# Moving twelve products of a projection tile into the first attention units

## The diff under test

Tile 10 gets eight products in each of units 0, 1 and 2; tiles 11 to 14 get four in each of six units, from unit 3 on. So the tiles end in units 2, 8, 14, 20 and 26 instead of 5, 11, 17, 23 and 29, and everything that follows the end of a tile (the eviction, ScalarE's and VectorE's splits) stands three units sooner. The tiny product stays in unit 30, and the split of the second tile of `w_out` in unit 31.

```diff
-        PART = 6
         S_WIDE = 32
-
-        def chunk_of(u):
-
-            return Z2_AHEAD + u // PART
+        pieces = {u: (Z2_AHEAD, range(8 * u, 8 * u + 8)) for u in range(3)}
+        for u in range(3, 3 + 6 * (len(Z2_TILES) - Z2_AHEAD - 1)):
+            c, part = divmod(u - 3, 6)
+            pieces[u] = (Z2_AHEAD + 1 + c, range(4 * part, 4 * part + 4))
 
         def chunk_ends(u):
 
-            c = chunk_of(u) - 1
-            return c if u and u % PART == 0 and c < len(Z2_TILES) else None
+            c, done = pieces.get(u - 1, (None, range(0)))
+            return c if done.stop == 3 * KD else None
...
                     z2, mx = st.z2, st.mixer
-                    c, part = chunk_of(u), u % PART
-                    if c < len(Z2_TILES):
-                        if part == 0:
+                    if u in pieces:
+                        c, part = pieces[u]
+                        if part.start == 0:
                             pe.wait_ge(S["w_lo"], z2.chunk0 + c + 1)
-                            pe.wait_ge(S["z_taken"], z2.at("z_taken", max(c, Z2_AHEAD - 1) if c > Z2_AHEAD else Z2_AHEAD - 1))
-                        n = 3 * KD // PART
-                        mm = products(bank(0), c % 2, KD, hh_lat, hl_lat, T, part=range(part * n, (part + 1) * n))
-                        if part == PART - 1:
+                            pe.wait_ge(S["z_taken"], z2.at("z_taken", c if c > Z2_AHEAD else c - 1))
+                        mm = products(bank(0), c % 2, KD, hh_lat, hl_lat, T, part=part)
+                        if part.stop == 3 * KD:
                             mm.then_inc(S["chunk_done"], 1)
```

## The program it belongs to

```
x = x + 0.5 * swiglu(rmsnorm(x, ffn1_norm), ...)
h = rmsnorm(x, mix_norm)
z = h @ w_in                       # 1024 -> 1830 columns
ya = mla_mixer(...)                # 6 heads of 96, causal softmax attention
yb = pool_mixer(...)               # moving averages
yc = fox_mixer(...)                # 6 heads of 64, causal, with forget gates
x = x + concat(ya, yb, yc) @ w_out
x = x + 0.5 * swiglu(rmsnorm(x, ffn2_norm), ...)
```

## The kernel as it stood

| | us |
|---|---|
| median of 3 runs | 3466.71 |
| lowest and highest of them | 3464.25, 3468.79 |
| the profiled execution | 3462.9 |
| its span, first to last instruction | 3461.1 |
| the attention stage of block 2, first layer (first scores to the first product of `w_out`) | 1978.48 to 2091.60 |
| the same, second layer: first scores | 2928.97 |

### One profiled run, no edit

How to read it: one execution, slowest core, us unless ns; L and a number is a source line. 1 busy time by engine, 2 the same in 40 slices (tenths; PEclk the granted TensorE clock), 3 DMA queues, 4 the chain that set the end, 5 groups by cost and what they waited for, 6 DMA issues and landing times.

```text
span 3461.1 us, 47213 instructions
## 1 busy us (share of the span) xinstructions
PE 3385.7 (98%) x17172; PEld 2786.3 (81%) x17172; DVE 1838.8 (53%) x2785; ACT 1202.3 (35%) x1886; POOL 387.6 (11%) x415
## 2 busy tenths in 40 slices
PE   8999999999999999999999999999999999999998
PEld 5878888888877788888888777888888887778887
DVE  5777866455358444454345665434543456654343
ACT  4364322122157332233232464323332324633232
POOL 0023200000202200020001242000200012420001
PEclk9989999999999999999999999999999999999999
DMA  6311333334220133333333312333333333123332
GB/s 221 121 31 38 105 125 109 122 122 131 60 71 25 51 101 97 97 92 97 97 97 103 85 32 67 99 95 97 91 97 97 97 97 85 32 70 98 94 97 92
DMA packets 551253, 314.76 MB, mean 91 GB/s; under 512 B 31103, under 2 KB 524889, under 8 KB 551129
## 3 DMA queue, kind: packets, MB, share of 16 engines
q1 hardware_dynamic: 550608, 312.99, 30.3%
q10 hardware_dynamic: 520, 0.13, 0.0%
HBM read 310.98 MB, written 2.10 MB: 90 GB/s over the span
## 4 chain that ended last, share of the span: by engine, by line
PE 90%; DVE 5%; ACT 3%; issue 1%; POOL 1%; DMA 0%; SPq 0%; DVEq 0%; ACTq 0%; POOLq 0%
PE ps L880 26%; PE ps L882 25%; PE ps L884 25%; PE ps L1467 2%; PE ps L1434 2%; PE ps L1113 1%; DVE scr L2148 1%; PE ps L1400 1%; PE ps L976 1%; PE ps L975 1%; PE ps L974 1%; DVE nmax L2418 1%; ACT w_hi_sb L1501 1%; PE ps L1013 1%; DVE hl_lat L2136 1%
## 5 line engine op out<-in xcount | busy, mean ns | idle before, releaser
L1913 DVE TENSOR_TENSOR w_lo_sb<-w_raw,w_hi_sb 128x1024 fp32r<-128x1024 f32 (+1 forms) x460 | 588.7, 1280 | 1159.6 <-ACT w_hi_sb L1501 1158.0
L1501 ACT ACTIVATE w_hi_sb<-w_raw 128x1024 fp32r<-128x1024 f32 (+1 forms) x460 | 506.4, 1101 | 1308.0 <-PE ps L884 1279.5
L880 PE MATMUL ps<-hh_lat,w_lo_sb 128*128 128x512 f32 x1712 | 681.6, 398 | 11.9 <-DVE z L2018 6.1
L882 PE MATMUL ps<-hl_lat,w_hi_sb 128*128 128x512 f32 x1712 | 670.2, 391 | 0.0
L884 PE MATMUL ps<-hh_lat,w_hi_sb 128*128 128x512 f32 x1712 | 669.3, 391 | 0.0
L880 PEld LDWEIGHTS ps<-hh_lat,w_lo_sb 128*128 128x128 f32 x1712 | 323.0, 189 | 84.6 <-issue 11.2
L882 PEld LDWEIGHTS ps<-hl_lat,w_hi_sb 128*128 128x128 f32 x1712 | 323.1, 189 | 68.2 <-issue 4.3
L884 PEld LDWEIGHTS ps<-hh_lat,w_hi_sb 128*128 128x128 f32 x1712 | 322.4, 188 | 66.8
L880 PE MATMUL ps<-h2h,w_lo_sb 128*128 128x512 f32 x704 | 275.2, 391 | 1.9 <-DVE z L2387 1.5
L880 PE MATMUL ps<-m2h,w_lo_sb 128*128 128x512 f32 x704 | 273.9, 389 | 0.0
L884 PE MATMUL ps<-h2h,w_hi_sb 128*128 128x512 f32 x704 | 273.9, 389 | 0.0
(11 more groups left out here) (386 smaller groups left out, 5508.2 us busy)
## 6 DMA issues: line engine op xcount, KB each, us to landing
w_raw<-in_ffn_w_gu SPq DMA_DIRECT2D x176, 512.0 KB, 3.8
w_raw<-in_w_ff SPq DMA_DIRECT2D x128, 512.0 KB, 4.0
w_raw<-in_ffn_w_down SPq DMA_DIRECT2D x64, 704.0 KB, 4.5
z<-in_w_mod SPq DMA_DIRECT2D x64, 512.0 KB, 5.1
w_raw<-in_w_in SPq DMA_DIRECT2D x56, 512.0 KB, 3.9
w_raw<-in_w_out SPq DMA_DIRECT2D x32, 512.0 KB, 3.8
scr<-in_w_mod SPq DMA_DIRECT2D x16, 512.0 KB, 5.1
scr<-in_w_mod SPq DMA_DIRECT2D x2, 2048.0 KB, 14.6
```

The lines of the kernel that those rows point to most:

```text
L880: mm = nc.tensor.matmul(dst, wl, hi[:, k, 0:n], start=(k == 0), stop=False)
L882: mm = nc.tensor.matmul(dst, wh, lo[:, k, 0:n], start=False, stop=False)
L1501: nc.scalar.activation(w_hi_sb[:, slot, 0:width], w_raw[:, slot, 0:width], ACT.Copy).then_inc(S["w_hi"], 1)
L1913: nc.vector.tensor_tensor(w_lo_sb[:, slot, 0:width], w_raw[:, slot, 0:width], w_hi_sb[:, slot, 0:width].bitcast(F32), ALU.subtract).then_i ...
```

## Timing with the edit

New time over old: 1.002, so close to no change.

The changed kernel takes 3471.65 us (median of 20 runs, 3467.49 to 3473.59), the kernel before 3464.64 in the runs beside it (20, 3458.32 to 3469.29). The ratio is 1.002, 95% interval 1.0013 to 1.0026: slower by 4.5 to 9 us, right at the 0.2% that the prediction called no change. The forecast was 2.0 us slower, 3468.7, in a range of 3462 to 3474; it was counted from the median of three runs, 3466.71, which is 2.1 us above that of the twenty.

The account below looks back on a forecast made before the run. VectorE's order was taken to bound the stage's head, TensorE units 10 to 26, ScalarE the end after unit 30. Gains of 1.7 us against 3.7 of dips made it 2.0 us slower: 3464.9 profiled, 3.8 more as median, 3468.7; range 3462 to 3474.

Parts of the forecast that it names:

- to P_9, clock full after the change: Stage start to unit 9's products: 1.2 us gained in the first layer, 0.9 in the second.
- dips after unit 3: Slow clock after the wait at unit 3: one dip of 1.5 us in each layer.
- dips after unit 9: Slow clock after the wait at unit 9: as likely as not, so 0.75 us in each layer.
- dips that fall into waiting: Slow-clock time that falls into waiting itself: some 0.8 of the 4.5 us of dips.
- step 6: Slow clock after the waits at units 3 and 9: 4.5 us of dips in both layers, 3.7 net.
- Steps 1 and 2: Head: waits in units 2 to 4 go, 2.9 us; new wait of 2.8 to 3.1 before unit 3's products.
- Step 3: Units 3 to 9: new wait of about 2.2 us before unit 9's products; 1.2 and 0.9 ahead by layer.
- Step 4: Middle, units 15 and 21: evictions in odd units cost 0.3 us per layer for both; bounds 0 and 0.8.
- Step 5: Tail, units 27 to 29: losing 2.9 us of TensorE work gains only 0.1 us per layer.
- no dip: Rival: no slow clock follows the moved waits; 1.7 us faster, 3465.0 us; chance 0.12.
- the tail paying: Rival: units 27 to 29 gain up to 2.9 us more per layer; 3463 with dips, 3459.2 without; chance 0.08.
- long dips after both waits: Rival: 2.9 us lost to slow clock after units 3 and 9 in each layer; 3476.6 us; chance 0.12.

Follow-up runs that it names:

- Experiment 1: Changed kernel with VectorE's scan of the forget gates moved from unit 2 to unit 10; 3463.61 us, ratio 0.9991 to the kernel before.
- experiment 6: Changed kernel with 12 extra products that nobody reads in units 28 and 29; 3472.2 us, ratio 1.0024 to the kernel before.
- Experiment 4: Changed kernel with the first w_out tile's split put back to unit 30 (ScalarE) and 32 (VectorE); 3469.52 us, ratio 1.0007 to the kernel before.
- Experiment 7: Kernel before with only VectorE's scan of the forget gates moved from unit 2 to unit 10; 3463.64 us, ratio 1.0.
- experiment 3: Changed kernel with products that nobody reads filling the waits at units 3, 9 and 30; 3464.3 us, ratio 0.9996 to the kernel before.
- experiment 9: Kernel before with products that nobody reads filling its waits in units 2, 3 and 6; 3459.34 us, ratio 0.9987.
- experiment 8: Kernel before with tile 10 in six products in each of units 0 to 3, later tiles left from unit 6; 3456.0 us, ratio 0.9979.

## Review

### Why the prediction was right, and where its sizes were off

The range held, and the waits and dips that its steps name were seen. That the result lies within 3.0 us of the forecast is in part luck: the forecast was counted from a median that was 2.1 us high. Of the change itself 2.0 us were forecast and 7.0 measured, and counted from 3464.64 the same range would end at 3471.9, 0.3 us above the result. The change in the profiled stages, +5.0 us against the +2.0 of the sum, both layers together:

| term of the sum | predicted | measured | from |
|---|---|---|---|
| to P_9, clock full after the change | -2.1 | -2.25 | P_9 at 27.97 after P_0 without the dip; before 29.22 and 28.97 |
| units 9 to 26 | +0.6 | +1.0 | 0.5 per layer, dips taken out |
| the tail at full clock | -0.2 | 0.0 | last scores of unit 26 to the end: 40.39, before 40.37 |
| dips after unit 3 | +3.0 | +3.1 | 1.57 per layer |
| dips after unit 9 | +1.5 | +1.6 | none in the first layer, 1.56 in the second |
| dips that fall into waiting | -0.8 | 0 | see step 6 |
| dips in the tail | none | +1.5 | second layer only |

The row of the tail goes from the last scores of unit 26, and the second layer's first row from its P_0; in the kernel before these are

```profile
2051.23 0.22 PE L1418 MATMUL ps<-mask_r,ident_r 128*128 128x128 f32 x1
...
2929.77 0.44 PE L880 MATMUL ps<-hh_lat,w_lo_sb 128*128 128x512 f32 x1
```

*Steps 1 and 2* were right. P_3 came 11.33 us after P_0; the 1990.6 of the prediction is 11.33 after 1979.27. The wait was 3.40 where 2.8 to 3.1 were given, so TensorE stood there a little earlier than worked out. Experiment 1 shows that the scan is what delays it.

*Step 3* was right. From the maximum of unit 5 (1998.60) to P_9 (2010.06) are 11.46 us, given 11.4; the wait was 2.13, given 2.2.

*Step 4*: 0.25 and 0.17 us of waits, where 0.3 in all was given; 0.5 was lost from P_9 to unit 26. The rest was not traced.

*Step 5* was right in its result: the products that left the tail gave nothing, shown twice, by the equal stretch from unit 26 on and by experiment 6. The maximum of unit 30 came 0.97 us later than before, counted from that of unit 26, given 0.9. Experiment 4 adds what the step argued: the split in front of that maximum eats about 1.1 us per layer that would otherwise have been gained. Whether those come from the twelve products or from the eviction that left unit 30 with them, no run separates.

*Step 6* is the term that was mis-sized: 3.7 us net of dips predicted, 6.2 measured. The price of one dip was right (1.5, measured 1.53 to 1.57). Two things were not. None of it fell into waiting: the chain from P_3 to P_9 runs through scores that TensorE makes at the slow level, so the wait at P_9 only moved. And dips in the tail, after the waits of unit 30 on, were not in the sum; of the two there, the first layer's was free, the second's cost 1.53. That is why dips can't be priced by their length, but by whose work sets the time beneath them.

*What bounds the kernel*: the prediction put the scan and the rotations of queries 2 and 3 into the chain that sets the head of the kernel before. Experiment 7 shows that the scan isn't in it. The numbers didn't suffer, as the sum took TensorE's own row of the query of head 4 as its start.

*The rivals*: no dip, and the tail paying, are out; long dips after both waits didn't come in this execution, but the rival isn't out: in experiments 4 and 6, which leave the head as the change has it, the second layer's dip after P_3 held the clock at 0.50 for six microseconds and more (2944 to 2950, 2950 to 2956), and P_9 came 2.6 and 3.0 us later than at full clock. With the costly dips taken out on both sides the change costs 1.98 us per layer (111.65 in experiment 3 against 109.67 in experiment 9). Of the net 5.0 us, some 4 are therefore the change itself and some 1 a difference in dips: before had 5.1 us of them (112.33 and 112.09 less 109.67 twice), after 6.1. The prediction's way to the sum, which books the loss of before's dips as a gain, hides this.

How often each dip comes can't be read from one trace per kernel, but the mean granted clock of every execution beside the experiments is on record. It is 0.9884 in the changed kernel (20 executions), 0.9897 in the kernel before (75), and 0.9905 and 0.9916 with the waits filled (experiments 3 and 9). Between executions of the same kernel 0.001 of clock goes with some 1.9 us, an estimate fitted to all of these executions. By that about 2.5 us of the loss go with the clock, and the larger part, as in the traces, is the change itself. What stays open is when a dip comes, and how long it holds.

### What to carry to other kernels

Taking work off an engine gains nothing in a stretch where other engines set the pace; when moving it, look at what moves with it, here the evictions, and at what they stand behind on their own engine, since the next first product will wait for that. Move only the half that fills waits: eight products early and the later tiles left in place was 9 us faster, the whole change 7 us slower. All of this was seen in one kernel. Where a wait can't be removed, price the slow clock after it as well as the wait.

### What the runs showed of the hardware

That products nobody reads make a kernel faster was not expected in this size: 42 to 58 of them in the two layers took 5 to 8 us off both kernels, and the granted clock behind the filled waits was 1.00 where it had been at 0.50 to 0.73. A dip isn't tied to the length of one wait: 1.41 us with 0.79 us shortly before it was followed by a clock of 0.57 in one layer and of 1.00 in the other (experiment 8), and the wait of 2.13 at P_9 likewise by 1.00 and 0.72. The Trainium skill, page "TensorE: Matmul & The Clock Gate", section "Part 1: The HAM clock gate", says of the ramp at a kernel's start that it varies between runs and shouldn't be fitted to one count; these pairs, each of two layers of one execution, show the like for dips inside a kernel. Its figure of under 1% of a span holds for the 5 to 6 us here too, but these were as large as the whole effect of the change.
